# Seven block products for pairs of token blocks in the second MLP product

**Profiler page.** The page is one execution under the profiler, slowest core; times in us unless marked ns, Lnnn a source line. Parts: engine busy times, 40 slices in busy tenths (PEclk is TensorE's granted clock), DMA queues, the critical chain, the costliest instruction groups (busy, mean ns, idle before and its releaser), DMA issues.

```text
span 1265.2 us, 20102 instructions; the slowest of 8 cores (1242.4 to 1265.2 us)
## 1 busy us (share of the span) xinstructions
PE 1224.7 (97%) x7094; PEld 657.9 (52%) x7094; DVE 720.2 (57%) x1206; ACT 436.7 (35%) x988; POOL 96.6 (8%) x150
## 2 busy tenths in 40 slices
PE   3899999999999999999999999999999999999996
PEld 2665665455555555555555545555445545544553
DVE  3467866666666543333332476766655656653776
ACT  5577876431111332111111255421112121123453
POOL 3004433200000000000000000000000000000000
PEclk9899999999999999999999999999999999999999
DMA  8930001535336312111222900032230330033222
GB/s 227 244 103 26 26 2 37 114 62 106 67 66 111 75 34 34 34 34 34 41 40 57 312 1 1 6 79 41 33 62 1 68 65 2 1 67 68 84 101 102
DMA packets 16168, 84.41 MB, mean 67 GB/s; under 512 B 2128, under 2 KB 2224, under 8 KB 10432
## 3 DMA queue, kind: packets, MB, share of 16 engines
q0 software_dynamic: 8784, 58.76, 23.4%
q1 hardware_dynamic: 7136, 24.03, 5.1%
q10 hardware_dynamic: 144, 0.26, 0.1%
HBM read 124.40 MB, written 8.91 MB: 105 GB/s over the span
## 4 chain that ended last, share of the span: by engine, by line
PE 91%; DMA 4%; DVE 1%; ACT 1%; issue 1%; POOL 1%; POOLq 0%; DVEq 0%; ACTq 0%
PE psf L494 90%; DMA wsl_a<-w_ada 3%; PE psf L504 2%; DMA wsl_a<-w_conv 1%; DVE Bt_a L487 1%; ACT Bt_a L439 0%; ACT hT_a L480 0%; DVE x_a L461 0%; DVE S_a L461 0%; POOL xb_a L577 0%; DVE tmp_a L446 0%; POOL wsl_a L540 0%; POOL S_bf_a L455 0%; ACT on_a L439 0%; ACT h32T_a L439 0%
## 5 line engine op out<-in xcount | busy, mean ns | idle before, releaser
L494 PE MATMUL psf<-hT_a,wsl_a 128*128 128x384 bf16 (+1 forms) x3488 | 665.7, 348 | 3.0 <-DMA wsl_a<-w_conv 1.3
L494 PEld LDWEIGHTS psf<-hT_a,wsl_a 128*128 128x128 bf16 x3488 | 340.5, 98 | 299.3 <-issue 7.4
L439 ACT ACTIVATE tmp_a<-psf 128x512 f32<-128x512 f32 (+1 forms) x280 | 149.0, 533 | 530.9 <-PE psf L494 519.7
L494 PE MATMUL psf<-wsl_a,aT_a 128*128 128x512 bf16 (+1 forms) x1096 | 238.1, 377 | 0.0
L494 PEld LDWEIGHTS psf<-wsl_a,aT_a 128*128 128x128 bf16 x1096 | 107.2, 98 | 126.2 <-issue 0.2
L446 DVE TENSOR_TENSOR tmp_a<-tmp_a,psf 128x384 f32<-128x384 f32 (+1 forms) x80 | 48.6, 608 | 158.6 <-ACT tmp_a L439 158.6
L446 DVE TENSOR_TENSOR aT_a<-tmp_a 128x384 bf16<-128x384 f32 (+1 forms) x128 | 78.6, 616 | 96.1 <-ACT tmp_a L439 93.7
L446 DVE TENSOR_TENSOR x_a<-x_a,tmp_a 128x512 f32<-128x512 f32 x171 | 117.6, 689 | 18.6 <-DVE tmp_a L446 4.0
L446 DVE TENSOR_TENSOR tmp_a<-psf,g2b_a 128x512 f32<-128x512 f32 (+1 forms) x137 | 94.0, 686 | 59.2 <-PE psf L494 58.3
L455 POOL TENSOR_SCALAR S_bf_a<-S_a,dec 128x256 bf16<-128x256 f32 x64 | 59.1, 941 | 124.6 <-DVE S_a L461 124.6
L494 PE MATMUL psf<-ogT_a,wsl_a 128*128 128x384 bf16 (+1 forms) x320 | 65.4, 347 | 0.0
(11 more groups left out here) (163 smaller groups left out, 895.7 us busy)
## 6 DMA issues: line engine op xcount, KB each, us to landing
wsl_a<-w POOLq DMA_DIRECT2D x16, 1024.0 KB, 9.6
wsl_a<-w_ada POOLq DMA_DIRECT2D x12, 1024.0 KB, 12.6
x_a<-x_cur SPq DMA_DIRECT2D x17, 512.0 KB, 6.3
wsl_a<-w_merge POOLq DMA_DIRECT2D x8, 1024.0 KB, 8.9
out<-x_a SPq DMA_DIRECT2D x15, 512.0 KB, 2.7
wsl_a<-w_conv POOLq DMA_DIRECT2D x8, 768.0 KB, 8.1
xb_a<-x_cur SPq DMA_DIRECT2D x9, 512.0 KB, 4.7
xb_a<-x_cur POOLq DMA_DIRECT2D x8, 512.0 KB, 19.8
```

What stands on the lines that cost most here:

```text
L439: P.op("act", lambda e: e.activation(out=out, in_=in_, func=func, **kw), r, w, cost=0.19 + 0.00083 * size(in_) + (0.2 if "accum_out" in kw ...
L494: ins = e.matmul(out=o, lhsT=l, rhs=rh, start=st, stop=sp_)
```

**Starting point.**

| what | value |
|---|---|
| median of 3 executions | 1265.73 us (1265.2 to 1265.75) |
| profiled execution, span of the slowest core | 1265.2 us |
| even cores | 1260.4, 1261.5, 1265.2, 1261.9 us |
| odd cores | 1243.7, 1243.2, 1242.4, 1245.4 us |
| TensorE busy | 1224.7 us (97%) |
| VectorE busy | 720.2 us (57%) |
| ScalarE busy | 436.7 us (35%) |
| mean granted TensorE clock | 0.989 to 0.997 of full speed |

**Task.**

```python
D_MODEL = 1024; BATCH = 4; SEQ = 4096; D_FF = 4096
...
    # (token mixing gives x)
    h2 = modulate(rmsnorm(x, norm2_w[l]), shift2, scale2)
    m = jnp.square(jax.nn.relu(h2 @ w_mlp1[l])) @ w_mlp2[l]
    x = x + gate2[:, None, :] * m
return rmsnorm(x, final_norm_w)
```

**Change tried.** The second product is taken for two token blocks at a time, as a 2x2 by 2x2 block product (token block by half of the quarter's channels, times half of the channels by half of the output), in the seven-product form of Strassen and Winograd: 28 matmuls of 512 columns where there were 32. Four sums of activation blocks are made for each pair and four of weight blocks for each quarter, all in bf16 on VectorE. Partial sums that several outputs share stay in a PSUM bank: a later product is accumulated on top of what has already been read out. Gate2 is multiplied into the weights once in each quarter, in place, so that each product is only added to `x1`. The 17th block is computed the plain way. The next quarter's weights are prepared after the last read of the old ones, and the order of the stages is written out anew. The square may now go to ScalarE or VectorE in every quarter. The new buffers `tw` and `sa` lie where the merge's `zT`, the first gate `g1b` and the normalised `xn2` were.

```diff
--- before.py
+++ after.py
@@ -429,6 +429,8 @@
             shv = B("shv", [2, 512], F32, oF + 8 * KB)
             xn2 = B("xn2", [7, 1024], BF16, oF)
             fnw = B("fnw", [1024], F32, oF)
+            tw = [B(f"tw{i}", [4, 512], BF16, o * KB) for i, o in enumerate((oD // KB + 24, oD // KB + 28, oF // KB + 4, oF // KB + 8))]
+            sa = [B(f"sa{i}", [4, 128], BF16, oE + i * KB) for i in range(3)]
             tmps = [B(f"tmp{i}", [512], F32, oT + i * 2 * KB) for i in range(NTMP)]
             tmp_pairs = [B(f"tmpp{i}", [2, 512], F32, oT + i * 4 * KB) for i in range(NTMP // 2)]
 
@@ -487,11 +489,11 @@
                 V(lambda e: e.tensor_tensor_scan(out=out, data0=d0, data1=d1, initial=initial, op0=ALU.mult, op1=ALU.add), out, r, w,
                   each=0.0022)
 
-            def MM(mms, r, w):
+            def MM(mms, r, w, more=False):
                 def fn(e):
                     ins = None
                     for (o, l, rh, st, sp_) in mms:
-                        ins = e.matmul(out=o, lhsT=l, rhs=rh, start=st, stop=sp_)
+                        ins = e.matmul(out=o, lhsT=l, rhs=rh, start=st, stop=sp_, skip_group_check=more)
                     return ins
                 P.op("pe", fn, r, w, cost=0.05 + sum(max(0.027, 0.000418 * size(m[2]) * (4 if m[2].dtype == F32 else 1)) for m in mms))
 
@@ -1418,7 +1420,6 @@
                 w, h_ = T.w, hT[t]
                 if t == 0:
                     w1s[qd] = [use("w1", 2 * qd), use("w1", 2 * qd + 1)]
-                    w2s[qd] = [use("w2", 2 * qd), use("w2", 2 * qd + 1)]
                 a_ = aT[ai[0] % 3]
                 ai[0] += 1
                 ats[qd, t] = a_
@@ -1434,16 +1435,30 @@
                         if mb == 1:
                             flush()
                         o = a_.t[:, mb, 0:w]
-                        if qd == 3 and t > 0:
-                            P.op(("act", "dve"), (lambda e: e.activation(out=o, in_=r_[:, 0:w], func=AF.Square),
-                                                  lambda e: e.tensor_tensor(out=o, in0=r_[:, 0:w], in1=r_[:, 0:w], op=ALU.mult)),
-                                 rk, a_.k((mb * 512, w)), cost=(0.19 + 0.00083 * w, 0.13 + 0.00109 * w))
-                        else:
-                            Vtt(o, r_[:, 0:w], r_[:, 0:w], ALU.mult, rk, a_.k((mb * 512, w)))
+                        P.op(("act", "dve"), (lambda e: e.activation(out=o, in_=r_[:, 0:w], func=AF.Square),
+                                              lambda e: e.tensor_tensor(out=o, in0=r_[:, 0:w], in1=r_[:, 0:w], op=ALU.mult)),
+                             rk, a_.k((mb * 512, w)), cost=(0.19 + 0.00083 * w, 0.13 + 0.00109 * w))
                         if t == NT - 1 and mb == 7:
                             done_w(2)
                     return (1.73 * w / 512, f)
                 return [piece(mb) for mb in range(8)]
+
+            def w2_prepare(qd):
+
+                w2s[qd] = [use("w2", 2 * qd), use("w2", 2 * qd + 1)]
+                for n in range(2):
+                    w_, wk = w2s[qd][n]
+                    for kh in range(2):
+                        o = w_[:, 4 * kh:4 * kh + 4, :]
+                        Vtt(o, o, gb[1].t[:, n * 512:(n + 1) * 512].unsqueeze(1).to_broadcast([128, 4, 512]), ALU.mult,
+                            [wk] + gb[1].k((n * 512, 512)), [("wq", kh, n)])
+                quad = {(kh, n): (w2s[qd][n][0][:, 4 * kh:4 * kh + 4, :], [w2s[qd][n][1], ("wq", kh, n)]) for kh in range(2) for n in range(2)}
+                t_ = [(b.t[:, :, :], b.k()) for b in tw]
+                for o, x, y, op in ((0, quad[0, 1], quad[0, 0], ALU.subtract), (1, quad[1, 1], t_[0], ALU.subtract),
+                                    (2, quad[1, 1], quad[0, 1], ALU.subtract), (3, quad[1, 0], t_[1], ALU.subtract)):
+                    V(lambda e, o=o, x=x, y=y, op=op: e.tensor_tensor(out=t_[o][0], in0=x[0], in1=y[0], op=op), t_[o][0],
+                      x[1] + y[1], t_[o][1], each=0.00055)
+                w2s[qd] = quad, t_
 
             def store(s, n=None, eng="sp"):
                 r = slice(s * 128, (s + 1) * 128)
@@ -1476,16 +1491,10 @@
                 s, c, j = NS - 1, main[-1].n - 1, (NS - 1) % 4
                 halves = []
                 for n, parts in ((0, ((0, 512),)), (1, ((0, 256), (256, 256)))):
-                    w_, wk = w2s[3][n]
                     for o, m in parts:
-                        p_, pk, _ = bank()
-                        MM([(p_[:, 0:m], a_.t[:, jj, c * 128:(c + 1) * 128], w_[:, jj, o:o + m], jj == 0, jj == 7)
-                            for jj in range(8)], [wk] + a_.k(), pk)
+                        p_, pk = plain(3, a_, c, n, o, m)
                         xo, xk = x1[s].t[:, n * 512 + o:n * 512 + o + m], x1[s].k((n * 512 + o, m))
-                        t_, tk = tmp()
-                        Vtt(t_[:, 0:m], p_[:, 0:m], gb[1].t[:, n * 512 + o:n * 512 + o + m], ALU.mult,
-                            pk + gb[1].k((n * 512 + o, m)), tk)
-                        Vtt(xo, xo, t_[:, 0:m], ALU.add, xk + tk, xk)
+                        Vtt(xo, xo, p_[:, 0:m], ALU.add, xk + pk, xk)
                     j_, jk = tmp()
                     A(j_[:, :].bitcast(BF16)[:, 0:512], x1v(s, n), AF.Square, x1k(s, n), jk + [("sso", n)],
                       accum_out=sso[:, n:n + 1])
@@ -1502,29 +1511,82 @@
                 A(x1v(s, 0), f_[:, :], AF.Copy, fk + [("rstd", j)], x1k(s, 0), scale=rstd[:, j:j + 1])
                 store(s, 0, eng="act")
 
+            def plain(qd, a_, c, n, o=0, m=512):
+
+                p_, pk, _ = bank()
+                quad = w2s[qd][0]
+                MM([(p_[:, 0:m], a_.t[:, jj, c * 128:(c + 1) * 128], quad[jj // 4, n][0][:, jj % 4, o:o + m], jj == 0, jj == 7)
+                    for jj in range(8)], quad[0, n][1] + quad[1, n][1] + a_.k(), pk)
+                return p_, pk
+
+            def pair(qd, s):
+
+                quad, t_ = w2s[qd]
+                av = []
+                for j in range(2):
+                    T = [T for T in main if T.s0 <= s + j < T.s0 + T.n][0]
+                    a_, c = ats[qd, T.i], s + j - T.s0
+                    for kh in range(2):
+                        av.append((a_.t[:, 4 * kh:4 * kh + 4, c * 128:(c + 1) * 128],
+                                   [k for m in range(4) for k in a_.k(((4 * kh + m) * 512 + c * 128, 128))]))
+                a11, a12, a21, a22 = av
+                sv = [(b.t[:, :, :], b.k()) for b in sa] + [a21]
+                for o, x, y, op in ((0, a21, a22, ALU.add), (1, sv[0], a11, ALU.subtract),
+                                    (3, a11, a21, ALU.subtract), (2, a12, sv[1], ALU.subtract)):
+                    V(lambda e, o=o, x=x, y=y, op=op: e.tensor_tensor(out=sv[o][0], in0=x[0], in1=y[0], op=op), sv[o][0],
+                      x[1] + y[1], sv[o][1], each=0.00055)
+                s1, s2, s4, s3 = sv
+
+                def prod(bk, l, r, new):
+                    p_, pk, _ = bk
+                    MM([(p_[:, :], l[0][:, j, :], r[0][:, j, :], new and j == 0, j == 3) for j in range(4)],
+                       l[1] + r[1] + ([] if new else pk), pk, more=not new)
+
+                def to(bk, j, n):
+                    p_, pk, _ = bk
+                    Vtt(x1v(s + j, n), x1v(s + j, n), p_[:, :], ALU.add, x1k(s + j, n) + pk, x1k(s + j, n))
+
+                bx, by, bz = bank(), bank(), bank()
+                prod(bx, a11, quad[0, 0], True)
+                to(bx, 0, 0)
+                prod(by, s1, t_[0], True)
+                to(by, 1, 1)
+                prod(bx, s2, t_[1], False)
+                to(bx, 0, 1)
+                prod(by, s4, quad[1, 1], False)
+                to(by, 0, 1)
+                prod(bx, s3, t_[2], False)
+                to(bx, 1, 1)
+                prod(bz, a12, quad[1, 0], True)
+                to(bz, 0, 0)
+                prod(bx, a22, t_[3], False)
+                to(bx, 1, 0)
+
             def w2_stage(qd, t):
-                a_ = ats[qd, t]
                 T = main[t]
-
-                def piece(c):
+                s_end = T.s0 + T.n
+
+                def piece(s):
                     def f():
-                        s = T.s0 + c
-                        if qd == 3 and s == NS - 1:
-                            last_subtile(a_)
+                        if s < NS - 1:
+                            pair(qd, s)
+                            both = (s, s + 1)
+                        elif qd == 3:
+                            last_subtile(ats[qd, t])
                             return
-                        for n in range(2):
-                            w_, wk = w2s[qd][n]
-                            p_, pk, _ = bank()
-                            MM([(p_[:, :], a_.t[:, jj, c * 128:(c + 1) * 128], w_[:, jj, :], jj == 0, jj == 7) for jj in range(8)],
-                               [wk] + a_.k(), pk)
-                            add_x1(s, n, p_, pk, gb[1])
+                        else:
```

(47 more changed lines are left out.)

**Predicted.** The prediction took TensorE to bound the MLP: -28 us of matmuls, +5 waits within pairs, +3 and +2 weight preparation, +5 at the end, -13 us in sum, giving 1252.5 us, range 1242 to 1264.

**After the run.** The edit saved 1.4% of the run time.

The changed kernel takes 1249.27 us (median of 4, 1248.21 to 1249.97) against 1265.74 us before: a ratio of 0.9863, 95% interval 0.9851 to 0.9876, 16.5 us less. The profiled execution spans 1247.7 us on its slowest core.

The account below looks back on a forecast made before the run.

Parts of the forecast that it names:

- 28 us of matmuls gone, on the path as long as TensorE is fed: MLP second product: seven products in place of eight remove 128 matmuls of 512 columns at 0.219 us each, -28 us.
- bf16 sums at 0.4 to 0.69 us, an estimate without a row: Four bf16 sums per pair on VectorE at 0.4 to 0.69 us each, making 6.4 to 7.6 us of VectorE work.
- waits within a pair, 5 us: Inside a pair TensorE waits to reuse a bank until it is read out; first-layer products can fill in, +5 us.
- The forecast's way to a slower kernel: Sums at float32 price, bank waits 22 us, preparations 12 us, end 5 us: 39 us against 28 saved, 1277 us; slower 0.13.
- preparation in the three later quarters, 3 us: Weight multiplications and sums, about 15 us a quarter on VectorE, mostly hidden by two first-layer tiles: +3 us for three quarters.
- preparation in the first quarter, 2 us: The same weight multiplications and sums in the first quarter, whose buffers come free late: +2 us.
- the end, 5 us: Last three pairs with six normalisations: VectorE about 9 us a pair against 6.1 us of products, +5 us.

**Why the prediction was right.**

The measured time was 1249.27 us, inside the forecast 1242 to 1264 and 3.2 us below the likeliest value of 1252.5: 16.5 us less than before where 13 had been forecast (13 us off 1265.7 are 1252.7, the 0.2 is a slip). The main mechanism was right; of the terms of its sum two were too large and one too small, and their errors partly cancel.

**The main cause.** TensorE bounds the MLP, and the change takes 128 matmuls of 0.2159 us, 27.6 us, out of it. With eight plain products put back, and all else of the change kept (order of the stages, gate in the weights, squares free to go to ScalarE), the kernel took 1266.13 us, the time of the kernel before (ratio 0.9999). The lighter VectorE gives nothing by itself: in that kernel its busy time was 56 us in 200 where it had been 121 before the change, and TensorE was busy in all 200 both times. The clock has no part in it: the mean granted clock of the slowest core was 0.992 of full speed before and 0.991 after.

**The size, as a sum.** On each even core, from the last transposes ahead of the MLP to the last matmul: 427.1 us before, 411.3 after, 15.8 us less. So 11.8 of the removed 27.6 us were lost to new waits. The starts of the matmuls on one even core, whose stretch lost 16.1 us, show where:

| where | lost (us) |
|---|---|
| up to the end of the first pair: 4.6 waiting, 1.5 of filler (matmuls without use that the program puts into a planned idle time) | 6.1 |
| sixteen waits of 0.24 for a shared bank, in the middle | 3.9 |
| before the last pair | 1.4 |
| before the last product | 0.25 |

Together 11.7, against 27.6 - 16.1 = 11.5. Runs agree: without the gate multiplications in the first quarter the stretch was 5.9 us shorter; with a PSUM bank for each product (and so without the waits for a shared one) 4.9 us, in which the gap before the last pair had shrunk by 1.2 us and the first quarter lost 0.8 us more; with both 10.6 us, which leaves 1.2 us above 427.1 - 27.6. The time after the last matmul became 0.3 us shorter: 15.8 and 0.3 are 16.1 us, with 16.5 in the medians.

Point by point:

- *28 us of matmuls gone, on the path as long as TensorE is fed:* right, 27.6.
- *bf16 sums at 0.4 to 0.69 us, an estimate without a row:* right at its lower end, 0.418 us for 512 elements; a weight sum of 2048 took 1.22 us. The Trainium skill, "VectorE: DVE Perf Modes", section "What auto-detection actually checks", says that an operation with two tensor sources reaches the mode of two elements at a time only if every tensor is 16 bits wide with a step of one element. The trace agrees: 2048 elements took 1.22 us all in bf16 and 2.29 us with the float32 gate as one input. (The gate is also read four times over in one instruction, and no run parts the two.)
- *waits within a pair, 5 us:* right in mechanism and near in size: 3.9 us in the middle and some 0.9 us in the first pair, which the table counts there. A product that goes on in a bank has to wait until the addition (0.69 us) has read it; from product to product of one bank that takes 1.97 us, and two products last 1.73. First-layer matmuls cover it where the schedule has put some in between; where it hasn't, it costs 0.24 us a time. The forecast allowed VectorE's load a share in this term, and in the middle it had none to speak of: even in a kernel with the gate multiplied on the outputs, VectorE busy for 86 of 100 us, TensorE stayed fed there. The forecast's way to a slower kernel, a wait of 0.7 us in each of 32 pairs and sums at the float32 price, did not come in this kernel: it had 0.24 us, sixteen times, and 0.42 us a sum.
- *preparation in the three later quarters, 3 us:* too high, nothing. It costs VectorE 4 x 2.29 + 4 x 1.22 = 14.0 us, begins 8 to 9 us after the first load is issued and is over 4.0 to 5.5 us before the first product wants it.
- *preparation in the first quarter, 2 us:* the term that was mis-sized: TensorE lost 6.1 us there, and the stretch was 5.9 us shorter without the gate multiplications in that quarter. The forecast thought of buffers that come free late. It did not ask when the weights land: their slots come free only when the output projection is done (loads issued at 817.3 and 819.0 us), the first multiplication waits for the landing (825.4 us), and the weight sums then stand behind 9.2 us of multiplications, while TensorE has only 3 groups of first-layer matmuls left to fill with and then idles or runs filler.
- *the end, 5 us:* too high. The forecast had added up all of VectorE's work in the last three pairs, 9 us a pair, as if TensorE had to wait for it. It had to once, 1.4 us before the last pair, where a normalisation of 1.28 us and an addition stood ahead of a sum that a product wanted; the last normalisations give way (on the slowest core they run from 1239.1 us on, after the last matmul at 1237.5). The time after the last matmul was 10.2 us, against 10.5 before. With plain products, and the gate in the weights, 8.2 us followed it: what that kernel gains there, the pairs take back. That the single addition of a reading gives these 2.3 us is likely, but no run shows it alone.

Two terms too high, by 3 and by some 4 us, and one too low by 4 us leave the 3 us between the forecast and the result.

**What the folded gate is for.** It does not speed up the kernel with plain products, but without it the seven products lose: with the gate multiplied on the outputs the kernel took 1284.44 us, 18 us more than before any change. A reading then costs two VectorE operations of 0.69 us, a pair 11.3 us beside 6.0 us of products. In the middle of the MLP, where first-layer matmuls lie between, TensorE was still busy in 99.4 us of 100. The loss came where these ran out: 29 of the 39 us that TensorE lost on one core lie after 1200 us, where VectorE was busy in 23.75 us of 25 and the pairs followed each other 11 to 16 us apart. The forecast's way to a slower kernel, VectorE too slow for a pair, is thus real, but it bites at the end of the program and not evenly in each pair. Fixing the squares on VectorE, on the other hand, cost nothing: 1247.31 us.

**Shared banks.** The Trainium skill, "Perfetto Trace Analysis", section "Matmuls", advises to let independent groups of matmuls go round different PSUM banks, so that VectorE's reading of one overlaps the next group. The trace agrees with its number: 0.24 us at each of sixteen places where a group has to go on in the bank that is still being read, 3.9 us in all, and none of these waits with a bank for each.

**What to carry to other kernels.**

A fast matrix product by blocks pays on a stretch that TensorE bounds (here 27.6 us of matmuls, of which 16 stayed), if each product is read with one VectorE operation and if other matmuls are at hand to lie between its dependent products: price the places where no such matmuls are left, the first pair and the last ones, by themselves, and in the middle the chain through a shared bank, 0.24 us a time here. For work that prepares weights ask first when they land and how many matmuls stand between that and their use; one quarter without such cover cost more than three with it. When two medians hold a scatter from stages that were not changed, compare the stretch between two fixed instructions on the same engine: here it agreed within 0.7 us over the four even cores in seven of eight kernels, and told apart what the medians could not.

**What was not expected of the hardware.**

- A wait of 0.24 us between two groups of matmuls leaves TensorE busy in the record: 8 matmuls read as 2.13 us in place of 1.89. Sixteen such waits made 3.9 us that the list of waits didn't show.
- The stretch of the MLP repeats to 0.01 us over four cores when TensorE never waits (427.14, 427.14, 427.13, 427.14), and spreads by 0.2 to 1.3 us where it does (410.86 to 412.16 in the changed kernel).
